# Decoder trunk: convolution taps and score pieces spread out, the convolution's root applied behind the output projection, residual kept times alpha

## The diff under test

The tables hand out more taps ahead of the tail: `TAPS` sums to 68 where it was 54, and a new table `TAPS_S` puts 9 more between the maxima of the scores of each of the first three head pairs. Taps of channel tiles 0 and 1 come ahead of those of 2 and 3, each tile signals its end, and the channel sums are taken in two halves. The scores of a head pair are issued two pieces at a time, ahead of every second product. The silu output times beta is split at once and goes into the first two output units unscaled by its root; the attention half is scaled by its own root times the convolution's standard deviation, and the residual multiplies the projection's result by the convolution's reciprocal root. x is stored times alpha, so ScalarE no longer touches the projections' results and VectorE gates and adds them from PSUM.

```diff
...
             .then_inc(s["ln_done"], 1)
-
-    def gated(dst, u, scale):
-
-        nc.scalar.activation(dst[:, 0:H], Z[u][:, 0], ACT.Copy, scale=scale).then_inc(s["gm_act"], 1)
-        nc.scalar.activation(dst[:, H:SEQ], Z[u][:, 1, 0:HP_], ACT.Copy, scale=scale).then_inc(s["gm_act"], 1)
...
             split(l, w + 2)
-            if l and 2 <= w <= 5:
+            if 2 <= w <= 5:
                 for j in range(2):
...
         sample_outputs(l, 3)
-        for c in range(CT):
-            act.wait_ge(s["c_norm"], nth(l, "c_norm", c))
-            nc.scalar.activation(y[:, c], y[:, c], ACT.Silu, scale=vec[:, V_CG + c:V_CG + c + 1],
-                                 bias=vec[:, V_CLB + c:V_CLB + c + 1]).then_inc(s["cz"], 1)
+        for c in range(CT + 1):
+            if c < CT:
+                act.wait_ge(s["c_norm"], nth(l, "c_norm", c))
+                nc.scalar.activation(y[:, c], y[:, c], ACT.Silu, scale=vec[:, V_CG + c:V_CG + c + 1],
+                                     bias=vec[:, V_CLB + c:V_CLB + c + 1]).then_inc(s["cz"], 1)
             if c == 1:
...
             if c:
-                act.wait_ge(s["cz"], nth(l, "cz", c - 1))
-                nc.scalar.activation(sqc[:, c - 1], y[:, c - 1], ACT.Square).then_inc(s["z_sq"], 1)
-        act.wait_ge(s["cz"], nth(l, "cz", CT - 1))
-        nc.scalar.activation(sqc[:, CT - 1], y[:, CT - 1], ACT.Square).then_inc(s["z_sq"], 1)
+                k = c - 1
+                act.wait_ge(s["cz"], nth(l, "cz", k))
+                nc.scalar.activation(h_hi[:, M_ORDER[k], :], y[:, k], ACT.Copy, scale=vec[:, V_BC + k:V_BC + k + 1])\
+                    .then_inc(s["m_hi"], 1)
+                nc.scalar.activation(sqc[:, k], y[:, k], ACT.Square).then_inc(s["z_sq"], 1)
         act.wait_ge(s["o_done"], nth(l, "o_done", 2 * CT - 1))
...
         nc.scalar.activation(sdm[:, SEQ:T], ps[:, 5, 0:NS], ACT.Sqrt, scale=1.0 / DA, bias=eps).then_inc(s["t_sd"], 1)
-        for n in range(2 * CT):
-            act.wait_ge(s["m_f"], nth(l, "m_f", n))
+        for n in range(CT, 2 * CT):
+            act.wait_ge(s["m_f"], nth(l, "m_f", n - CT))
             nc.scalar.activation(h_hi[:, M_ORDER[n], :], mt[:, n % 2, :], ACT.Copy).then_inc(s["m_hi"], 1)
-        g1 = section(l, G1)
         for m in range(KT):
...
             computed(l, u)
-            need(act, z_free[m % 2], z_taken(l, Z_OUT, m // 2 - 1))
             if l == 0 and u + 1 in (24, 26):
                 ada_copy(2 * SC2 + (u + 1 - 24) // 2)
-            gated(gm[:, m % 2], m % 2, g1[:, m, 0:1])
             if m < KT - 1:
...
             if i < KT:
-                restore(i, vec[:, V_G1:V_G1 + KT], vec[:, V_B1:V_B1 + KT])
-
-        g2 = section(l, G2)
+                restore(i, pend[:, 0], pend[:, 1])
+
         for m in range(KT):
...
             ins = nc.vector.scalar_tensor_tensor(out=yp, in0=up, scalar=tap, in1=yp, op0=ALU.mult, op1=ALU.add)
-        tap_step[c] = st.of(ins)
+        if w < CW - 1:
+            tap_step[c] = st.of(ins)
+        else:
+            ins.then_inc(s["conv_done"], 1)
...
                 return
-            conv_tap(min(open_, key=lambda c: tap_step[c]))
+            conv_tap(min((c for c in open_ if c // 2 == open_[0] // 2), key=lambda c: tap_step[c]))
...
-    def residual(l, dst, u, m, gs, done_gm):
-
-        out4 = Z[u][:, 1, HP_:H].rearrange("p (b t) -> p b t", b=NB)
-
-        dve.wait_ge(s["gm_act"], done_gm)
-        st.link(nc.vector.tensor_tensor(by_seq(dst[:, SEQ:T]), out4, gs.unsqueeze(2).to_broadcast([P, NB, NT]), ALU.mult))
-        nc.vector.scalar_tensor_tensor(out=x[:, m, :], in0=x[:, m, :], scalar=ALPHA, in1=dst,
-                                       op0=ALU.mult, op1=ALU.add).then_inc(z_free[u], 1)
+    def prompt_halves(u, m):
+
+        return ((Z[u][:, 0], slice(0, H)), (Z[u][:, 1, 0:HP_], slice(H, SEQ)))
+
+    def sample_part(u):
+
+        return Z[u][:, 1, HP_:H].rearrange("p (b t) -> p b t", b=NB)
+
+    def mix_residual(m, g):
+
+        u, dst = m % 2, gm[:, m % 2]
+        hs = by_seq(dst[:, SEQ:T])
+        st.of(nc.vector.tensor_tensor(hs, sample_part(u), by_seq(rstdc[:, SEQ:T]), ALU.mult))
+        for z, part in prompt_halves(u, m):
+            st.of(nc.vector.scalar_tensor_tensor(out=dst[:, part], in0=z, scalar=g[:, m, 0:1], in1=rstdc[:, part],
+                                                 op0=ALU.mult, op1=ALU.mult))
+        st.wait(st.n - 2)
+        st.link(nc.vector.tensor_tensor(hs, hs, g[:, m, 1:].unsqueeze(2).to_broadcast([P, NB, NT]), ALU.mult))
+        nc.vector.tensor_tensor(x[:, m, :], x[:, m, :], dst, ALU.add).then_inc(z_free[u], 1)
+
+    def ffn_residual(m, g):
+
+        u, hs = m % 2, by_seq(gate[:, 0:NS])
+        st.wait(st.n)
+        st.of(nc.vector.tensor_tensor(hs, sample_part(u), g[:, m, 1:].unsqueeze(2).to_broadcast([P, NB, NT]), ALU.mult))
+        for z, part in prompt_halves(u, m):
+            st.of(nc.vector.scalar_tensor_tensor(out=x[:, m, part], in0=z, scalar=g[:, m, 0:1], in1=x[:, m, part],
+                                                 op0=ALU.mult, op1=ALU.add))
+        st.wait(st.n - 2)
+        xs = by_seq(x[:, m, SEQ:T])
+        nc.vector.tensor_tensor(xs, xs, hs, ALU.add).then_inc(z_free[u], 1)
...
             nc.vector.tensor_scalar(nm8[p % 2][:, two], mx8[p % 2][:, two], -SCALE, None, ALU.mult).then_inc(s["nm_ready"], 1)
+            conv_taps(between[q], CT)
...
     st.of(nc.vector.memset(eps, EPS))
-    st.of(nc.vector.memset(pend[:, 0], 1.0))
+    st.of(nc.vector.memset(pend[:, 0], ALPHA))
     st.of(nc.vector.memset(pend[:, 1], 0.0))
...
                 if j == 0:
-                    maxima(l, p)
+                    maxima(l, p, TAPS_S)
                 elif j == 1:
...
         conv_taps(CT * CW, CT)
-        st.wait(st.n)
-        dve.sem_inc(s["conv_done"], 1)
         sample_denominators(l, 3)
...
-        def scaled(n0, rstd_, src, beta, between=None):
-            for c in range(CT + 1):
-                if c < CT:
-                    n = n0 + c
-                    if n >= 2:
-                        dve.wait_ge(s["m_lo"], nth(l, "m_lo", n - 2))
-                    nc.vector.scalar_tensor_tensor(out=mt[:, n % 2, :], in0=src[:, c, :], scalar=vec[:, beta + c:beta + c + 1],
-                                                   in1=rstd_[:], op0=ALU.mult, op1=ALU.mult).then_inc(s["m_f"], 1)
-                if c == 1 and between:
-                    between()
-                if c:
-                    n = n0 + c - 1
-                    dve.wait_ge(s["m_hi"], nth(l, "m_hi", n))
-                    nc.vector.tensor_tensor(h_lo[:, M_ORDER[n], :], mt[:, n % 2, :], h_hi[:, M_ORDER[n], :].bitcast(F32),
-                                            ALU.subtract).then_inc(s["m_lo"], 1)
-
-        def sample_root():
-            dve.wait_ge(s["t_sd"], l + 1)
-            st.link(nc.vector.reciprocal(rstdm[:, SEQ:T], sdm[:, SEQ:T]))
-
+        for c in range(CT):
+            k = M_ORDER[c]
+            dve.wait_ge(s["m_hi"], nth(l, "m_hi", c))
+            nc.vector.scalar_tensor_tensor(out=h_lo[:, k, :], in0=y[:, c], scalar=vec[:, V_BC + c:V_BC + c + 1],
+                                           in1=h_hi[:, k, :].bitcast(F32), op0=ALU.mult, op1=ALU.subtract)\
+                .then_inc(s["m_lo"], 1)
+        dve.wait_ge(s["t_sd"], l + 1)
+        st.link(nc.vector.reciprocal(rstdm[:, SEQ:T], sdm[:, SEQ:T]))
         dve.wait_ge(s["z_sd"], l + 1)
+        st.link(nc.vector.tensor_tensor(rstdm[:], rstdm[:], sdc[:], ALU.mult))
+        for c in range(CT + 1):
+            if c < CT:
+                if c >= 2:
+                    dve.wait_ge(s["m_lo"], nth(l, "m_lo", CT + c - 2))
+                nc.vector.scalar_tensor_tensor(out=mt[:, c % 2, :], in0=oT[:, c, :], scalar=vec[:, V_BA + c:V_BA + c + 1],
+                                               in1=rstdm[:], op0=ALU.mult, op1=ALU.mult).then_inc(s["m_f"], 1)
+            if c:
+                k = M_ORDER[CT + c - 1]
+                dve.wait_ge(s["m_hi"], nth(l, "m_hi", CT + c - 1))
+                nc.vector.tensor_tensor(h_lo[:, k, :], mt[:, (c - 1) % 2, :], h_hi[:, k, :].bitcast(F32), ALU.subtract)\
+                    .then_inc(s["m_lo"], 1)
         st.link(nc.vector.reciprocal(rstdc[:], sdc[:]))
-        dve.wait_ge(s["cz"], nth(l, "cz", CT - 1))
-        scaled(0, rstdc, y, V_BC, sample_root)
-        scaled(CT, rstdm, oT, V_BA)
         st.restart()
-        need(dve, s["ln_done"], l * 2 * KT)
+        dve.wait_ge(s["ln_done"], l * 2 * KT + KT)
...
             computed(l, u)
-            residual(l, gm[:, m % 2], m % 2, m, g1[:, m, 1:], nth(l, "gm_act", 2 * m + 1))
+            mix_residual(m, g1)
             if m < KT - 1:
...
                 affine(vec[:, V_G1:V_G1 + KT], vec[:, V_B1:V_B1 + KT], section(l, SC2), section(l, SH2))
+                for j, v0 in enumerate((V_G1, V_B1)):
+                    st.link(nc.vector.tensor_scalar(pend[:, j], vec[:, v0:v0 + KT], ALPHA, None, ALU.mult))
         norm_last(l, 0)
...
```

(58 more changed lines are left out.)

## What the kernel has to compute

```python
for i in range(DEPTH):                       # DEPTH = 2
    sh1, sc1, g1, sh2, sc2, g2 = split(silu(c) @ w_ada[i] + b_ada[i], 6)
    h = x * (1 + sc1) + sh1
    z = h @ w_in[i]                          # -> q | k | v | GLU input
    o = dilated_attention(rope(q), rope(k), v)
    u = ga * sigmoid(gb)
    cz = silu(layernorm(depthwise_conv(u) + conv_b, conv_ln_g, conv_ln_b))
    mix = concat([rmsnorm(o, beta_attn), rmsnorm(cz, beta_conv)]) @ w_out[i]
    x = layernorm(alpha * x + g1 * mix, ln1_g, ln1_b)
    h = x * (1 + sc2) + sh2
    f = (silu(h @ w_gate[i]) * (h @ w_up[i])) @ w_down[i]
    x = layernorm(alpha * x + g2 * f, ln2_g, ln2_b)
```

## Baseline

| | |
|---|---|
| time, median of 3 | 1753.76 us (1752.16 to 1753.96) |
| profiled execution | 1753.72 us, span 1751.8 us |
| TensorE matmul busy | 1555.4 us, 89% |
| VectorE busy | 808.9 us, 46% |
| ScalarE busy | 576.9 us, 33% |
| chain that ended last | PE 81%, DVE 12%, ACT 4% |
| convolution taps (L867) in that chain | 5% of the span |

### Profiler output for the unedited kernel

One profiled execution on the slowest core, in us unless ns is written; L12 is line 12 of the kernel. 1 busy time (PEld: TensorE's weight loads), 2 busy tenths in 40 slices (PEclk: granted clock), 3 DMA queues, 4 the chain that ended last, 5 costly groups with the idle time before them and its releaser, 6 DMA issues.

```text
span 1751.8 us, 26106 instructions
## 1 busy us (share of the span) xinstructions
PE 1555.4 (89%) x11288; PEld 1391.6 (79%) x11288; DVE 808.9 (46%) x1145; ACT 576.9 (33%) x930; POOL 150.7 (9%) x130
## 2 busy tenths in 40 slices
PE   6999983696999999999969899836969999999995
PEld 3877761495999999989959876614959999999994
DVE  2874468537222222222267944685473333332225
ACT  3224461424332222222235244614353322222223
POOL 2000000024000000001131000000240000000112
PEclk8987996898999999999989979967989999999997
DMA  9573251052344444443213532420302222222321
GB/s 373 186 142 118 85 204 74 25 187 85 118 160 149 151 145 154 144 163 99 80 50 120 75 107 85 192 85 1 127 25 85 85 85 85 85 82 79 88 67 54
DMA packets 59521, 197.13 MB, mean 113 GB/s; under 512 B 22544, under 2 KB 22928, under 8 KB 48400
## 3 DMA queue, kind: packets, MB, share of 16 engines
q1 hardware_dynamic: 59408, 195.48, 33.7%
HBM read 187.27 MB, written 8.18 MB: 112 GB/s over the span
## 4 chain that ended last, share of the span: by engine, by line
PE 81%; DVE 12%; ACT 4%; issue 2%; DMA 1%; POOL 1%; SPq 0%; ACTq 0%; DVEq 0%; POOLq 0%
PE ps L1191 63%; DVE sb_y L867 5%; PE ps L1211 4%; PE ps L1297 3%; PE ps L1260 3%; PE ps L1220 2%; PE ps L1271 1%; PE ps L1318 1%; DVE sb_x L934 1%; ACT sb_E L586 1%; DMA sb_big<-w_ada 1%; DVE sb_rstd L939 1%; PE ps L1514 1%; PE ps L1370 1%; PE ps L1329 1%
## 5 line engine op out<-in xcount | busy, mean ns | idle before, releaser
L1191 PE MATMUL ps<-sb_h,sb_w_hi 128*128 128x288 f32 x4224 | 777.8, 300 | 0.0
L1191 PEld LDWEIGHTS ps<-sb_h,sb_w_hi 128*128 128x128 f32 x4224 | 631.6, 190 | 57.6 <-issue 56.7
L1191 PE MATMUL ps<-sb_h,sb_w_lo 128*128 128x288 f32 x2112 | 454.5, 296 | 0.0
L829 DVE TENSOR_TENSOR sb_w_lo<-sb_w_raw,sb_w_hi 128x1024 fp32r<-128x1024 f32 x192 | 239.6, 1249 | 380.2 <-ACT sb_w_hi L512 380.0
L1191 PEld LDWEIGHTS ps<-sb_h,sb_w_lo 128*128 128x128 f32 x2112 | 342.8, 190 | 0.0
L512 ACT ACTIVATE sb_w_hi<-sb_w_raw 128x1024 fp32r<-128x1024 f32 x192 | 201.7, 1052 | 188.4 <-PE ps L1191 171.8
L867 DVE SCALAR_TENSOR_TENSOR sb_y<-sb_uP,sb_vec,sb_y 128x512 f32<-128x512 f32 x240 | 163.0, 743 | 0.5
L1191 PE MATMUL ps<-sb_a_hi,sb_w_hi 128*128 128x288 f32 x704 | 151.5, 296 | 0.0
L1191 PE MATMUL ps<-sb_a_lo,sb_w_hi 128*128 128x288 f32 x704 | 150.2, 294 | 0.0
L1191 PE MATMUL ps<-sb_a_hi,sb_w_lo 128*128 128x288 f32 x704 | 150.0, 294 | 0.0
L1211 PE MATMUL ps<-sb_h,sb_w_hi 128*128 128x288 f32 x384 | 81.2, 333 | 65.2 <-DVE sb_h L852 50.4
(11 more groups left out here) (186 smaller groups left out, 1383.4 us busy)
## 6 DMA issues: line engine op xcount, KB each, us to landing
sb_w_raw<-w_mix SPq DMA_DIRECT2D x144, 512.0 KB, 3.5
sb_ring<-w_ada SPq DMA_DIRECT2D x40, 1024.0 KB, 5.9
sb_w_raw<-w_dn SPq DMA_DIRECT2D x32, 512.0 KB, 3.5
sb_ring<-vc_d SPq DMA_DIRECT2D x12, 1024.0 KB, 6.8
sb_big<-w_ada SPq DMA_DIRECT2D x8, 1024.0 KB, 12.5
sb_ring<-kc_d SPq DMA_DIRECT2D x8, 1024.0 KB, 7.9
sb_w_raw<-w_dn SPq DMA_DIRECT2D x16, 384.0 KB, 3.1
sb_cache_a<-kc_d SPq DMA_DIRECT2D x4, 1024.0 KB, 7.9
```

What stands on the lines that cost most here:

```text
L829: nc.vector.tensor_tensor(w_lo[:, g % NW, :], w_raw[:, g % NR, :], w_hi[:, g % NW, :].bitcast(F32), ALU.subtract)\
L1191: ins = nc.tensor.matmul(z[:, i], a[:, g % NW, w], b[:, k0 + k, i * H:(i + 1) * H], start=first and k == 0 and t == 0, stop=last and k == ...
```

## Forecast, written ahead of the run

The prediction took the kernel to wait for VectorE in each layer; 27.5 + 3 + 3 + 1 + 2 - 4 = 32.5 us a layer, 65 in all, took 1753.8 to 1688.8 us. It predicted 1688, between 1668 and 1704.

## Measured

The kernel now needs 5.6% less time.

The changed kernel takes 1655.21 us (median of 4, 1653.16 to 1655.65) against 1752.96 us (1751.31 to 1753.96): 97.8 us less, ratio 0.9441, 95% interval 0.9425 to 0.9457. The span of the profiled execution is 1653.1 us; TensorE's mean granted clock rose from 0.929 to 0.957, and its busy time fell from 1555.4 to 1506.2 us with the same 11288 matmuls.

A forecast was written before the change was run, and what follows sets the result against it.

The forecast's parts named there:

- The long row of taps: Last tap row near attention's end, 46 taps in 30.93 us: moving 41 earlier takes 27.5 us a layer off the path.
- half of the channel sums: After attention in each layer: half the channel sums, about 3 us of 6.07, runs under the last taps.
- a shorter wait in front of the scores: GLU stage, limited by VectorE: 8 taps less up to the first scores, counted as 2 us a layer gained.
- VectorE being late elsewhere: Taps between the maxima now and then hold score banks and the units' low parts: 4 us a layer lost.
- upside: First score stage: clock no longer falls to 0.50; half of that back in both layers gives about 1665 us.
- The root behind the projection: Output projection: convolution's half of two output units goes first, ahead of the squares' sums; counted as 3 us a layer gained.
- the residual from PSUM: Residuals taken straight from PSUM matter only at the end of a phase: about 1 us a layer gained.
- The strongest way to end slower: Spread taps delay VectorE's weight splits in twelve q, k, v units, 36 us a layer: about 1762 us; slower's chance 0.02.

## Review

### Why the prediction was right in its direction and wrong in its size

**The main cause.** The kernel fell from 1752.96 to 1655.21 us, by 97.8 us where 65 were forecast. Two parts of the change make up all of it. Taking the 41 taps a layer out of the last row is worth 60.8 us: with the old tap tables put back into the changed kernel it took 1716.03 us. Issuing the scores two pieces at a time is worth 36.6 us: with single pieces put back it took 1691.85 us, and the pairing alone took the kernel before from 1752.87 to 1715.89 us. 60.8 + 36.6 = 97.4 of 97.8 us.

**The long row of taps: right in sum, partly because two errors cancel.** The prediction counted 28.5 us a layer: 27.5 for the moved taps, 3 for half of the channel sums run under the last taps, 2 for a shorter wait in front of the scores, less 4 for VectorE being late elsewhere. Putting the old tables back cost 30.4 us a layer. The traces show where it lies. Before, TensorE waited 25.60 us for the taps ahead of the channel sums, in each layer:

```profile
302.89 6.07 PE L1220 MATMUL ps<-sb_y,sb_ones 128*128 128x288 f32 x16 [25.60 <-DVEq L1081]
```

That wait is gone. From the start of TensorE's sums over the attention output to the end of the channel sums passed 37.1 us before and pass 9.3 us in the changed kernel, 27.8 us less in each layer. The 3 us for half of the channel sums did not come as counted: the last tap now ends 2 us before TensorE gets to these sums, both halves stand behind it, and the 2.2 us that they are shorter (6.07 to 3.88) go with the granted clock, 1.00 where it was 0.67. The wait ahead of layer 1's scores fell from 4.52 to 1.57 us; the one of 3.18 us ahead of layer 0's, which is for another result of VectorE, stayed. The loss of 4 us a layer did not show: the second score stage took 14.35 us to the first transposed values with the taps among its maxima and 14.35 us in the kernel with the pairing alone, without them.

**The pairing: the step that failed.** The prediction gave it no term. It knew the half clock in the first score stage, and counted a way out of it only as an upside, to about 1665 us, which it tied to nothing in the change and left outside its range of 1668 to 1704 us. The pairing is worth 36.6 us, mainly by two mechanisms:

- *Two heads at once.* A score piece multiplies 64 partitions. The widest takes 1.12 us alone, and two of them, one head on partitions 0 to 63 and the other on 64 to 127, take 1.13 us together. With pairs made of two pieces of the same head, the two wide pairs took 3.54 us instead of 2.05 and the kernel 15.3 us more. The Trainium skill, "TensorE: Matmul & The Clock Gate", in the table of the section "Why this matters for your kernels", says that matmuls with a small contraction run concurrently when each lands in a row group of its own; the trace agrees, 1.13 us for two against 1.12 for one. The number was in the trace before. Its last head pair had no products between the pieces, and there all eight pieces, of the two heads in turn, took 4.00 us, although the singles of the third head pair cost 2 x (0.48 + 0.70 + 0.91 + 1.12) = 6.4 us. The row, from the timeline of TensorE in the kernel before:

```profile
240.83 4.00 PE L1297 MATMUL ps<-sb_qk 64*128 64x128 f32 x16
```

- *The clock of the first score stage.* Before, TensorE waited 3.18 us (layer 0) or 4.52 us (layer 1) ahead of it, its granted clock fell to 0.50, which is 1.2 GHz, and stayed there for 26 us while TensorE was busy all the time, until unbroken products came again. With pairs, twelve product matmuls run between scores in that stage instead of six, and the clock is back at 2.4 GHz some 6.5 us after the same 3.18 us wait in layer 0 (0.68 us for two product matmuls at 128.30 us, 0.43 at 129.46). In layer 1, behind 1.57 us of idle time, it does not fall at all. The stage, to the first transposed values, went from 26.1 us to 13.7 and 11.1 us. Same-head pairs, which do not run at once, recover too (0.54 us for two product matmuls 10 us after the wait), and are 21.3 us faster than single pieces. A shorter wait alone does not do it: with single pieces and only 1.56 us idle ahead of the stage the clock was 0.54. Nor does busy time alone. The window, from the kernel before, layer 1 (us, busy PE, PEld, DVE, ACT, POOL, PEclk, DMA share, GB/s):

```profile
999.80:1023.00 23.20, 23.15 (x59) 14.33 (x59) 7.72 (x23) 3.28 (x12) 0.00 (x0) 0.50 0.74 57
```

The Trainium skill, "TensorE: Matmul & The Clock Gate", in the same section "Why this matters for your kernels", advises to keep TensorE busy continuously to get to the full clock; here 23.15 busy of 23.20 us stood at 0.50, so in this stream that advice was not enough.

How the 36.6 us divide is an estimate. The 15.3 us by which same-head pairs are slower are the two heads at once. Of the 21.3 us by which they beat single pieces not all is clock: a stage at full clock took 17.24 us with single pieces and 16.47 with same-head pairs, and over four to six stages a run this 0.77 us makes 3 to 5 us, for fewer turns between pieces and products. The rest, some 17 us, is the clock.

What in those single-piece rows holds the clock down stays open: the second and third stages of the kernel before have the same singles at 1.00, and they came in at full clock. No run changed the length of the product rows alone. Each kernel left one trace, and the low stretch differs between them: with pairs and the old tap tables the clock did not fall in layer 0 behind the 3.18 us wait.

**The root behind the projection and the residual from PSUM: counted as 3 + 1 us a layer, worth none.** The kernel with the pairing alone took 1715.89 us; the one with pairing, root, residual and halved channel sums but the old tap tables took 1716.03 us, over 1711.70 to 1718.19. In the trace of layer 0, from the last normalised tile to the start of the third output unit passed 31.7 us before (327.2 to 358.9) and 31.0 after (281.8 to 312.85). The prediction counted the convolution's products as moved into TensorE's wait. They did move, but the sums of squares on which the attention half's root hangs now stand behind these 8.14 us of products, and TensorE waits 4.15 us for that half. With the sums put ahead of the products the kernel took 1642.09 us, 13.1 less. Of the residual: VectorE now takes 0.23 + 0.87 + 0.22 + 0.76 = 2.08 us per output unit where it took 0.23 + 0.76 us beside ScalarE. Ahead of the first of them also stands the reciprocal of the convolution's root, 3.79 us, which was moved and not saved: the first unit's products are done at 308.2 us and its residual starts at 310.87, behind that reciprocal. TensorE waits for it ahead of the third unit, 1.49 us in layer 0. The lines are from VectorE's timeline, and from the waits of the changed kernel (engine line waited for: us in total, times, longest us):

```profile
310.87 0.23 DVE L901 TENSOR_TENSOR sb_gm<-ps,sb_rstdc 128x64 f32<-128x64 f32 x1 [0.28 <-DVE sb_rstdc L1131]
...
PE ps L1207 <- DVE sb_x L907: 2.7, 2, 1.5
```

How much each of root and residual gives and takes by itself was not tried.

**The strongest way to end slower** was that the spread taps delay the weight splits by 3 us in each of the twelve units. It did not come: after nine taps in one gap VectorE still waited 2.40 us for the next weight's high part, and the second score stage fell from 17.24 to 14.35 us with nine taps among its maxima.

### What to carry to other kernels

For a matmul that reads 64 partitions look for a partner on the other 64 and issue them back to back: here two took the time of one. Price a reordering on TensorE by the rows in which the same instructions already stand back to back. When a stretch is busy but at 1.2 GHz, compare what stands between its long matmuls with a stretch at 2.4 GHz before blaming the wait ahead of it. When a scale is moved behind a product to start the product earlier, let the reductions that the next scale hangs on go first.

### What the runs showed of the hardware

TensorE stayed at half clock while it was busy nearly without a break: 23.15 of 23.20 us at 0.50 with single score pieces of 64 partitions between rows of six product matmuls. With them the clock also fell after only 1.56 us of idle time (0.54 over the stage). With pieces in twos the changed kernel was back at full clock about 6.5 us after a 3.18 us wait, and pairs that don't run at once 10 us after it at the latest; in one trace the clock did not fall behind that wait at all (1.00). Two 64x512 score pieces on the two halves of the partitions took 1.13 us, one alone 1.12 us.
